# Modulation chunks in groups over attention, and an expert's output gated before it is added to x

### What is the reference?

```python
for l in range(2):
    mod = split(silu(c) @ w_mod[l] + b_mod[l], 6)          # w_mod[l]: 1024 x 6144; the same for c_ctx
    h = modulate(rmsnorm(x, norm_mix[l]), mod[0], mod[1])
    x = x + mod[2] * (concat(diff_attention, latent_attention, hgrn2)(h @ w_in[l]) @ w_out[l])
    h = modulate(rmsnorm(x, norm_ffn[l]), mod[3], mod[4])
    if l == 0:
        y = (silu(h @ w_gate) * (h @ w_up)) @ w_down
    else:                                                  # latent tokens alone, top 2 of 8 experts
        y = 0
        for e in range(8):
            y = y + gates[:, e:e+1] * ((silu(h @ w_gate[e]) * (h @ w_up[e])) @ w_down[e])   # 1024 -> 2816 -> 1024
    x = x + mod[5] * y
return rmsnorm(x, norm_final)
```

### What was edited?

The 20 later chunks of w_mod are taken in five groups of 3, 5, 4 (layer 0) and 3, 5 (layer 1). The chunks of a group add up in one bank: the stationary operand is a window of cond_act shifted by two columns for each chunk, so each chunk's sums lie in rows of their own. One copy and one set of four products then serve the group. The first group of each layer is taken in the preparation of attention, the others are spread over the units. In the expert loop VectorE multiplies the output by the gate row before it is split (y_gated), and the scattered sums are added straight into x; moe_sum, its clearing and the four passes at the end go. The scatter moves from after slab 1 to after slabs 3 and 5, two half rows each in the banks tmp[2] and tmp[3], and the transposes of the pick matrices from after slab 3 to after slab 7. The gate rows of the second half of layer 1 are made between the logits of the two tiles instead of after both. The diff, cut:

```diff
-MOD_BESIDE = [[(0, n, kh) for n in range(MOD_FIRST, MOD_CHUNKS) for kh in range(2)] + [(1, n, kh) for n in range(4) for kh in range(2)],
-              [(1, n, kh) for n in range(4, MOD_CHUNKS) for kh in range(2)]]
-MOD_ORDER = [(0, n) for n in MOD_HEAD] + [(0, n) for n in range(MOD_FIRST, MOD_CHUNKS)] + [(1, n) for n in range(MOD_CHUNKS)]
+MOD_GROUPS = [[[(0, n) for n in range(4, 7)], [(0, n) for n in range(7, 12)], [(1, n) for n in range(4)]],
+              [[(1, n) for n in range(4, 7)], [(1, n) for n in range(7, 12)]]]
+assert MOD_FIRST == 4 and MOD_CHUNKS == 12
+MOD_WIDE = 5
+MOD_ORDER = [(0, n) for n in MOD_HEAD] + [("group", l, g) for l in range(2) for g in range(len(MOD_GROUPS[l]))]
...
-        scatter_banks = [tmp[2], tmp[3], tmp[1], tmp[0]]
+        scatter_banks = [tmp[2], tmp[3], tmp[2], tmp[3]]
+        last_banks = [tmp[2], tmp[3], tmp[1], tmp[0]]
...
+        def group_halves(l, g):
+
+            return [(ml, mn, c, kh) for c, (ml, mn) in enumerate(MOD_GROUPS[l][g]) for kh in range(2)]
+
+        def group_bank(g):
+            return (tmp[3], acc[3], acc[1])[g]
+
+        def columns_bank(g):
+            return (acc[1], acc[3], acc[1])[g]
+
+        def half_at(l, u):
+
+            return [(g, i) for g in range(1, len(MOD_GROUPS[l])) for i in range(len(group_halves(l, g))) if half_unit(l, g, i) == u]
+
+        def half_unit(l, g, i):
+
+            before = sum(len(group_halves(l, b)) for b in range(1, g))
+            every = sum(len(group_halves(l, b)) for b in range(1, len(MOD_GROUPS[l])))
+            return (before + i) * (len(units(l)) - 2) // every
+
+        def group_end(l, g):
+
+            return half_unit(l, g, len(group_halves(l, g)) - 1) + 1
...
+                if t == 0:
+                    gates_of_layer(1)
             mm.then_inc(*sig("routing_ps").did("logits"))
-            gates_of_layer(1)
...
-            def scatter(item, last):
-
-                pe.wait_ge(*(sig("y_last").at() if last else sig("e_y_lo").turn(1, item)))
+            def scatter(item, rs, last):
+
+                pe.wait_ge(*(sig("y_last").at(rs[0] // 2) if last else sig("e_y_lo").turn(1, item)))
                 pe.wait_ge(*sig("e_slot_pick").turn(0, item - 1))
-                pe.wait_ge(*sig("e_add").turn(3, item - 1))
-                pe.wait_ge(*sig("e_rest").turn(LAST, item - 1))
-                for r in range(4):
-                    t, n = divmod(r, 2)
-                    nc.tensor.matmul(scatter_banks[r][:, :], pick_slot[:, t, :], y_hi[:, n * 512:(n + 1) * 512], start=True, stop=False)
-                    nc.tensor.matmul(scatter_banks[r][:, :], pick_slot[:, t, :], y_lo[:, n * 512:(n + 1) * 512], start=False, stop=True)\
+                for r in rs:
+                    n, t = divmod(r, 2)
+                    if last:
+                        pe.wait_ge(*sig("e_add").turn(3, item - 1))
+                    else:
+                        pe.wait_ge(*(sig("e_add").turn(r - 2, item) if r >= 2 else sig("e_add").turn(r + 2, item - 1)))
+                    bank = (last_banks if last else scatter_banks)[r]
+                    nc.tensor.matmul(bank[:, :], pick_slot[:, t, :], y_hi[:, n * 512:(n + 1) * 512], start=True, stop=False)
+                    nc.tensor.matmul(bank[:, :], pick_slot[:, t, :], y_lo[:, n * 512:(n + 1) * 512], start=False, stop=True)\
                         .then_inc(*(sig("scatter_last") if last else sig("e_scatter")).did(r))
...
                 if j >= 2:
                     pe.wait_ge(*sig("e_rest").turn(j - 2, item))
-                elif j == 1:
-                    pe.wait_ge(*sig("e_add").turn(2, item))
-                else:
-                    pe.wait_ge(*sig("e_slot_pick").turn(0, item))
...
                     products(q, acc[part // 2], hg_hi, hg_lo, 4 * kh, 4, 0, kh == 0, kh == 1).then_inc(*sig("e_used").did(q))
-                    if q == 1:
-                        scatter(item, False)
-                    elif q == 3:
-                        pe.wait_ge(*sig("e_add").turn(3, item))
+                    if q == 3:
+                        scatter(item, (0, 1), False)
+                    elif q == 5:
+                        scatter(item, (2, 3), False)
+                    elif q == 7:
+                        pe.wait_ge(*sig("e_add").turn(2, item))
                         for t in range(2):
-                            mm = nc.tensor.transpose(tmp[0][:, t * P:(t + 1) * P], pick_tok[:, t, :].bitcast(F32), ident)
+                            mm = nc.tensor.transpose(tmp[2][:, t * P:(t + 1) * P], pick_tok[:, t, :].bitcast(F32), ident)
                         mm.then_inc(*sig("e_slot_ps").did(0))
...
                     if d == 3:
+                        pe.wait_ge(*sig("e_slot_pick").turn(0, item))
+                        pe.wait_ge(*sig("e_add").turn(3, item))
                         gather(sig("e_pick").turn(0, item), sig("e_gathered"))
...
-            scatter(end, True)
+            scatter(end, (0, 1), True)
+            scatter(end, (2, 3), True)
...
+            def mod_product(l, n, kh, bank, free, c=0, first=True, last=True):
 
                 i = slab_at[("mod", l, n, kh)]
                 if kh == 0 and free:
                     pe.wait_ge(*free)
                 pe.wait_ge(*loaded[i % RING].at(i))
+                o = 2 * (MOD_WIDE - 1 - c)
                 for kk in range(4):
-                    mm = nc.tensor.matmul(bank[32 * kk:32 * kk + 32, :], cond_act[:, 4 * kh + kk, :], view(raw, i, 4, 512)[:, kk, :],
-                                          start=(kh == 0), stop=(kh == 1))
+                    mm = nc.tensor.matmul(bank[32 * kk:32 * kk + 32, :], cond_act[:, 4 * kh + kk, o:o + 32], view(raw, i, 4, 512)[:, kk, :],
+                                          start=(first and kh == 0), stop=(last and kh == 1))
                 mm.then_inc(*slab_used.did(i))
 
-            def mod_columns(l, n, bank):
-
-                pe.wait_ge(*sig("mod_row").at((l, n)))
-                if mod_before(l, n):
-
-                    pe.wait_ge(*sig("mod_cols").at(mod_before(l, n)))
+            def mod_columns(key, m, bank):
+
+                pe.wait_ge(*sig("mod_row").at(key))
+                if mod_before(key):
+
+                    pe.wait_ge(*sig("mod_cols").at(mod_before(key)))
                 for k in range(4):
-                    mm = nc.tensor.matmul(bank[:, 2 * k:2 * k + 2], mod_row[:, k * P:(k + 1) * P], c_("pick"), start=True, stop=True)
-                mm.then_inc(*sig("mod_cols_ps").did((l, n)))
+                    mm = nc.tensor.matmul(bank[:, 2 * m * k:2 * m * (k + 1)], mod_row[:, k * P:(k + 1) * P], c_("pick")[:, 0:2 * m], start=True, stop=True)
+                mm.then_inc(*sig("mod_cols_ps").did(key))
...
+                    if s < len(group_halves(l, 0)):
+                        group_product(l, 0, s)
...
-                    if mods_beside(l, u):
-                        ml, mn, kh = mods_beside(l, u)
-                        c = u // 2
-                        if kh and c:
-                            mod_columns(*mods_beside(l, u - 2)[0:2], beside_bank(c - 1))
-                        mod_product(ml, mn, kh, beside_bank(c), sig("mod_cols").at(mods_beside(l, u - 4)[0:2]) if c >= 2 else None)
-                c = len(MOD_BESIDE[l]) // 2 - 1
-                mod_columns(*MOD_BESIDE[l][-1][0:2], beside_bank(c))
+                    if u == 0:
+                        group_columns(l, 0)
+                    for g in range(1, len(MOD_GROUPS[l])):
+                        if u == group_end(l, g) + 1:
+                            group_columns(l, g)
+                    for g, i in half_at(l, u):
+                        group_product(l, g, i)
...
                 high(2)
 
-                act.wait_ge(*sig("e_used").turn(E_SLABS - 1, item - 1))
                 act.wait_ge(*sig("e_scatter").turn(3, item - 1))
                 for h in range(2):
-                    nc.scalar.activation(y_hi[:, h * 512:(h + 1) * 512], acc[2 + h][:, :], ACT.Copy).then_inc(*sig("e_y").did(h))
+                    act.wait_ge(*sig("e_y_gated").turn(h, item))
+                    nc.scalar.activation(y_hi[:, h * 512:(h + 1) * 512], y_gated[:, h * 512:(h + 1) * 512], ACT.Copy).then_inc(*sig("e_y").did(h))
...
-                    if j == 0:
+                    if j == 1:
                         act.wait_ge(*sig("e_slot_ps").turn(0, item))
-                        nc.scalar.activation(pick_slot[:, :, :], tmp[0][:, 0:2 * P].rearrange("p (t n) -> p t n", t=2), ACT.Copy).then_inc(*sig("e_slot_pick").did(0))
+                        nc.scalar.activation(pick_slot[:, :, :], tmp[2][:, 0:2 * P].rearrange("p (t n) -> p t n", t=2), ACT.Copy).then_inc(*sig("e_slot_pick").did(0))
...
-            def add(r, at, signal):
-
-                t, n = divmod(r, 2)
+            def add(r, bank, at, signal):
+
+                n, t = divmod(r, 2)
                 dve.wait_ge(*at)
-                dst = moe_sum[:, t, n * 512:(n + 1) * 512]
```

(191 more changed lines are left out.)

9 lines of the change are left out of this document (removed).

### What does the profiler show before the change?

The page is one execution under the profiler, slowest core; times in us unless marked ns, Lnnn a source line. Parts: engine busy times, 40 slices in busy tenths (PEclk is TensorE's granted clock), DMA queues, the critical chain, the costliest instruction groups (busy, mean ns, idle before and its releaser), DMA issues.

```text
span 1942.3 us, 26171 instructions
## 1 busy us (share of the span) xinstructions
PE 1847.8 (95%) x9334; PEld 1489.9 (77%) x9334; DVE 1241.2 (64%) x1459; ACT 1023.4 (53%) x1190; POOL 98.8 (5%) x149
## 2 busy tenths in 40 slices
PE   5999989899999999989989899999999999999996
PEld 3888855687888888887846778788878888888885
DVE  2654455544333332653565588888989898989897
ACT  3633345534222222552345377777777777777774
POOL 0254000000000000023100000000000000000000
PEclk9999999999999999998999789999999999999998
DMA  8321139323323223232237479999999999999996
GB/s 306 125 66 57 44 128 309 128 66 99 97 87 109 66 93 102 87 101 65 79 129 224 147 259 369 336 359 333 365 328 363 333 369 325 371 327 361 334 360 232
DMA packets 213132, 409.77 MB, mean 211 GB/s; under 512 B 13761, under 2 KB 62017, under 8 KB 213057
## 3 DMA queue, kind: packets, MB, share of 16 engines
q1 hardware_dynamic: 213056, 408.75, 60.2%
HBM read 407.65 MB, written 1.05 MB: 210 GB/s over the span
## 4 chain that ended last, share of the span: by engine, by line
PE 84%; DVE 5%; issue 5%; ACT 3%; DMA 2%; POOL 1%; SPq 0%; ACTq 0%; DVEq 0%; PEldq 0%
PE acc L760 34%; PE acc L836 18%; PE acc L1073 9%; PE acc L863 3%; PE acc L896 2%; PE tmp L885 2%; PE tmp L1021 2%; DMA raw<-w_mod 2%; PE acc L1190 2%; PE acc L951 1%; PE acc L973 1%; PE acc L885 1%; PE tmp L754 1%; ACT w_hi L412 1%; DVE w_lo L415 1%
## 5 line engine op out<-in xcount | busy, mean ns | idle before, releaser
L1885 DVE TENSOR_TENSOR w_lo<-e_raw,w_hi 128x2048 fp32r<-128x2048 f32 (+1 forms) x288 | 603.5, 2112 | 99.4 <-ACT w_hi L1415 97.5
L1415 ACT ACTIVATE w_hi<-e_raw 128x2048 fp32r<-128x2048 f32 (+1 forms) x288 | 507.6, 1773 | 155.3 <-PE acc L760 155.2
L760 PE MATMUL acc<-w_hi,hg_hi 128*128 128x512 f32 x704 | 280.6, 399 | 3.8 <-DVE w_lo L1885 2.9
L760 PE MATMUL acc<-w_hi,hg_lo 128*128 128x512 f32 x704 | 275.7, 392 | 0.0
L760 PE MATMUL acc<-w_lo,hg_hi 128*128 128x512 f32 x704 | 275.3, 391 | 0.0
L415 DVE TENSOR_TENSOR w_lo<-raw,w_hi 128x2048 fp32r<-128x2048 f32 (+2 forms) x68 | 152.8, 2263 | 133.9 <-ACT w_hi L412 133.8
L412 ACT ACTIVATE w_hi<-raw 128x2048 fp32r<-128x2048 f32 (+2 forms) x68 | 125.5, 1868 | 81.8 <-PE acc L836 62.5
L760 PEld LDWEIGHTS acc<-w_hi,hg_hi 128*128 128x128 f32 x704 | 132.8, 189 | 33.6 <-DVE w_lo L1885 6.5
L760 PEld LDWEIGHTS acc<-w_hi,hg_lo 128*128 128x128 f32 x704 | 132.7, 188 | 28.4
L760 PEld LDWEIGHTS acc<-w_lo,hg_hi 128*128 128x128 f32 x704 | 132.9, 189 | 26.0
L836 PE MATMUL acc<-w_hi,hT_hi 128*128 128x512 f32 x368 | 145.3, 395 | 5.2 <-DVE hT_lo L2338 5.2
(11 more groups left out here) (345 smaller groups left out, 3012.8 us busy)
## 6 DMA issues: line engine op xcount, KB each, us to landing
e_raw<-moe_w_gate SPq DMA_DIRECT2D x183, 512.0 KB, 5.4
e_raw<-moe_w_up SPq DMA_DIRECT2D x180, 512.0 KB, 5.1
e_raw<-moe_w_down SPq DMA_DIRECT2D x176, 512.0 KB, 6.1
raw<-w_mod SPq DMA_DIRECT2D x96, 512.0 KB, 5.0
raw<-w_in SPq DMA_DIRECT2D x44, 512.0 KB, 4.7
raw<-ffn_w_gate SPq DMA_DIRECT2D x22, 512.0 KB, 4.1
raw<-ffn_w_up SPq DMA_DIRECT2D x22, 512.0 KB, 5.1
raw<-ffn_w_down SPq DMA_DIRECT2D x20, 512.0 KB, 5.0
```

Of the source, the lines that this page charges most:

```text
L760: mm = nc.tensor.matmul(bank[:, :], st[:, k0 + kk, :], e_moving(wt, q, kk, n0), start=(first and kk == 0 and wt is w_hi and st is st_hi), ...
L1415: ins = nc.scalar.activation(hi, src, ACT.Copy)
L1885: ins = tt(lo, src, hi.bitcast(F32), ALU.subtract)
```

### How long did it take before?

| | |
|---|---|
| time, median of 3 | 1942.82 us (1941.99 to 1944.27) |
| profiled execution | 1944.4 us, span 1942.3 us |
| TensorE busy | 1847.8 us (95%) |
| VectorE, ScalarE busy | 1241.2 us (64%), 1023.4 us (53%) |
| chain that ended last | TensorE 84%, VectorE 5%, issue 5%, ScalarE 3%, DMA 2% |
| expert products (L760) in the chain | 34% |

### What did the forecast say?

TensorE was taken to bound the kernel, with 84% of the chain. Loop +27, attention -16, end -7 and routing +2.5 gave +6.5 us, so about 1949 us, range 1937 to 1960.

### Faster or slower?

The kernel now needs 1.4% more time.

The change made the kernel slower: 1970.5 us (1969.22 to 1971.74) against 1943.55 us (1941.99 to 1948.39), ratio 1.0135, 95% interval 1.0119 to 1.0151. The profiled spans differ by 25.1 us.

The account below looks back on a forecast made before the run.

Parts of the forecast that it names:

- The wait after slab 7: Expert loop: TensorE waits from 1251.6 to about 1254.5 for the third addition, nearly 3 us, where it had no wait.
- The start of the loop: Expert loop: a wait of about 0.7 us goes; about 1.4 us of waits at slabs 2 and 3 replace it.
- The loop in all: Expert loop, start and wait after slab 7 together: net about +3.4 us an expert, +27 us in all.
- Attention: Both layers: column products from 20 sets to 5 (-12 us), and layer 0's idle 7 us shrink; -16 us.
- The end: Kernel end: four 1.23 us passes and four of eight half-row operations go, one gate product pair comes; -7 us.
- the routing: Routing: gate rows placed ahead of the second tile's logits delay VectorE's choice of experts; +2.5 us.
- The forecast's strongest rival: Attention frees more idle, -28 us, first units no longer waiting for transfers; wait after slab 7 stays; 1937 us; faster 0.26.

### Why the prediction had the right sign and the wrong size

The main cause of the 27 us is one wait in each of the eight experts. The change put two transposes on TensorE right after slab 7, in a bank that VectorE must first empty by an addition; VectorE issues that addition only behind the split of slab 9 and the product for e_tok. TensorE stood idle 2.9 us an expert, 23.0 in all, and the slab behind ran at a lower granted clock in five of the eight. With those transposes two slabs later, and ScalarE's copy of them one group later, the changed kernel took 1938.6 us instead of 1970.5: the wait and what follows it cost 32 us, and the rest of the change gave 5 to 6 back. With such a wait put alone into the kernel before, 2.4 us an expert, it took 22.0 us more.

The prediction was 1949 us, 1937 to 1960; 1970.5 lies outside. Its terms add up to 6.5 us over before, and the spans differ by 25.1. Of the 18.6 us between, 10.5 are the loop's, 7.2 attention's and 0.8 the end's. Two steps failed: the loop's sum put at nothing what happens on TensorE behind the wait, and attention's sum took products removed from TensorE off the time in full. Step by step:

- **The wait after slab 7** was forecast at nearly 3 us, as the time from the end of slab 7 to the end of the product for e_tok in the trace before, plus one addition. It was 2.9 us. Right.
- **What follows the wait** was not in the sum at all, and is the largest part of what the loop's term missed. In the eight experts the slab behind the wait took 3.76, 4.35, 2.78, 4.35, 2.78, 4.36, 2.79 and 4.35 us, against 2.73: together 7.7 us more. Over the stretches with 4.35 us the granted clock was 0.65 or 0.66, over those with 2.78 it was 1.00. The two transposes took 0.44 us in seven experts and 0.69 in the first, where they took 0.22 before and in the run with them two slabs later: 2.0 us more in all, and most of that at a granted clock of 1.00.
- **The start of the loop** was forecast as one wait of 0.7 us replaced by 1.4 us. With the transposes later, what remained of the loop's loss was 100.13 us an expert against 99.49, so 0.6 us. The net was right, each side less so: TensorE's waits went from 5.5 to 7.6 us over seven experts, 0.3 us each, and slab 3 behind them took 3.02 us instead of 2.73.
- **The loop in all** was forecast at +27 us and took 37.5: 104.14 us an expert against 99.49, and 5.0 in the first. The wait (23.0), its followers (7.7 and 2.0) and the start (0.6 an expert, 5.1) make 37.8. The forecast's own two terms, 2.9 and 0.7 us, make 3.6 an expert and not the 3.4 put down, so 29 us; measured, these two were 28.1.
- **Attention** was forecast at -16 us, of which 12 were column products removed and the rest idle time that was to shrink, and gave 8.8; with the w_mod chunks in groups as the only change to the kernel before, the time fell by 8.4. The count of column products was right, and TensorE's busy time in the units fell by 18 us. But about 12 of these are twelve half chunks, 0.99 us each, that only moved into the preparation. In layer 0 they fitted there (24.9 us both times), in layer 1 the six made it 3.7 us longer (20.1 against 16.4). The idle time did not shrink: in the units of both layers it grew by 4.7 us, from 9.6 to 14.2, in layer 0 mostly ahead of the transposes of the probabilities, where TensorE's waits for ScalarE's copy of the unit before went from 4.7 to 8.5 us. And once the last w_mod slab was done, layer 1's units ended with 10.7 us at a granted clock of 0.50. Layer 1 gave 0.7 us in all. The step that failed is to take TensorE's removed and moved work off the time in full: 18 us less busy time made the units 13.5 us shorter, and 3.7 of these came back in the preparation.
- **The end** was forecast at -7 us and gave 6.2; **the routing** at +2.5 and took 2.6, of which 1.7 us are a first gather at clock 0.50 (3.65 us for 16 products that took 1.97). Only the other 0.9 can be the forecast's reason, that the gate rows delay VectorE's choice of experts: the sum was right by luck.

The forecast's strongest rival, that attention frees 28 us, did not come: it gave 8.8, and its idle time grew.

### What carries over to other kernels?

Before an instruction is moved on an engine that runs in order, ask what its buffer waits for and what stands ahead of that on the other engine: the full length of VectorE's queue counts, not the one addition. With a ring of three, the split of slab 9 can start only when slab 6 is used up and ends 4.2 us later (1.92 on ScalarE, 2.28 on VectorE), which is 1.5 us after slab 7's products of 2.73. Whatever TensorE wants from VectorE behind that split costs it so much and more; with the transposes two slabs later it waited for nothing. And price a new wait of TensorE with what stands behind it: a slab straight behind a wait took 3.0 us instead of 2.73 at full clock, and one in which the clock fell took 4.4.

### What did the runs show that was not expected?

The clock's fall depends on more than the wait's length. The same 2.9 us wait brought a granted clock of 0.65 in the next 4.9 us and then 1.00 in the next expert, by turns; a wait of 2.4 us brought a slow slab in one expert of eight; and at the end of layer 1's attention a wait of 1.3 us, for ScalarE's copy of the probabilities, stood between 1.00 and 0.50. Layer 1's last 10.7 us then ran at half clock, where the kernel before had run its last 11.0 us at 1.00 with w_mod products between the units. With the groups as the only change the same fall came, and eight value products took 1.60 us where they took 0.84. So part of what these products cost in the kernel before may have been given back by the clock that they kept up; no run puts them back alone, so this is not shown.
